# Issuing the first four expert weight units ahead of the last modulation store on the load queue

## The edit

The first four units of the expert loads (gate and up weights of both experts of pair 0) are issued after the rows of ln1 and ahead of the store of modulation block 2, the rows ctx2 and lat2, and the late loads. The list from which places are dealt out is changed in the same way.

```diff
+AHEAD_OF_ROWS = 4
+
+
 def early_units(l):
     return [("early", l, ch) for ch in range(CH)] if l < DEPTH else []
 
@@ def loads_of(l):
     loads = early_units(0) if l == 0 else []
     loads += [("win", u) for u in range(IN_UNITS)] + early_units(l + 1)
     loads += [("mod", b, ch) for b in range(1, MOD_BLOCKS) for ch in range(CH)]
-    loads += [("wout", u) for u in range(OUT_UNITS)] + [("rows", n) for n in ROW_FILLS]
-    return loads + EXPERT_LOADS
+    loads += [("wout", u) for u in range(OUT_UNITS)] + [("rows", n) for n in ROW_FILLS[:2]]
+    loads += EXPERT_LOADS[:AHEAD_OF_ROWS] + [("rows", n) for n in ROW_FILLS[2:]]
+    return loads + EXPERT_LOADS[AHEAD_OF_ROWS:]
 
@@ block.sync
                 store_rows(l, 1)
                 load_rows(l, "gate1")
                 load_rows(l, "ln1")
+                for unit in EXPERT_LOADS[:AHEAD_OF_ROWS]:
+                    load(l, unit)
                 store_rows(l, 2)
                 load_rows(l, "ctx2")
                 load_rows(l, "lat2")
                 load_late(l)
-                for unit in EXPERT_LOADS:
+                for unit in EXPERT_LOADS[AHEAD_OF_ROWS:]:
```

## The computation

```python
def modulation(cond, w_mod, b_mod):
    m = jax.nn.silu(cond) @ w_mod + b_mod
    return jnp.split(m[:, None, :], 6, axis=-1)   # shift1, scale1, gate1, shift2, scale2, gate2

def post_norm_residual(x, y, gate, w, b):
    return layer_norm(ALPHA * x + gate * y, w, b)

def channel_sublayer(x, shift, scale, gate, p):
    h = x * (1 + scale) + shift
    y = hier_moe(h, p['router_group'], p['router_expert'], p['exp_w_gate'], p['exp_w_up'], p['exp_w_down'])
    return post_norm_residual(x, y, gate, p['ln2_w'], p['ln2_b'])
...
    y = merge_mixers(na_o, ret_o, ret_g, diff_o, p, lam_init)    # ends in mix @ w_out
    x = post_norm_residual(x, y, gate1, p['ln1_w'], p['ln1_b'])
    x = channel_sublayer(x, shift2, scale2, gate2, p)
```

## Baseline

| What | Value |
|---|---|
| Median of three runs | 1090.65 us (1088.41, 1090.65, 1091.98) |
| Span of the profiled execution | 1085.6 us |
| Granted TensorE clock, mean | 0.991 |
| PE busy | 1033.9 us (95%) |
| DVE busy | 428.1 us (39%) |
| HBM traffic | 333.60 MB read, 28.25 MB written, 333 GB/s over the span |
| Load queue waiting for PE L1308 (output projection) | 66.2 us, 8 times |
| Load queue waiting for mod_rows to land | 13.4 us, 4 times |
| DVE L2606 waiting for the rows (ring<-mod_rows) | 13.0 us, 2 times |

### Its profile

The page is one execution under the profiler, slowest core; times in us unless marked ns, Lnnn a source line. Parts: engine busy times, 40 slices in busy tenths (PEclk is TensorE's granted clock), DMA queues, the critical chain, the costliest instruction groups (busy, mean ns, idle before and its releaser), DMA issues.

```text
span 1085.6 us, 16580 instructions
## 1 busy us (share of the span) xinstructions
PE 1033.9 (95%) x6604; PEld 685.8 (63%) x6605; DVE 428.1 (39%) x1034; ACT 233.2 (21%) x562; POOL 184.7 (17%) x190
## 2 busy tenths in 40 slices
PE   8999999999999999999989999999999999998885
PEld 2766877547866665555548577774787666655442
DVE  0034556225874221131164454542587622113117
ACT  0322325120021111111232332432001111111123
POOL 0122502005011111111111200200501111111112
PEclk9999999999989999999999999999999999999998
DMA  8995932698999999999989922226897999999984
GB/s 353 281 291 118 355 144 93 259 372 300 377 357 389 417 420 418 418 418 417 402 286 300 285 78 78 92 84 231 285 423 305 399 418 419 418 418 418 419 354 168
DMA packets 101682, 338.63 MB, mean 312 GB/s; under 512 B 20220, under 2 KB 61260, under 8 KB 69476
## 3 DMA queue, kind: packets, MB, share of 16 engines
q1 hardware_dynamic: 87456, 309.31, 74.0%
q0 software_dynamic: 13280, 25.08, 7.1%
q10 hardware_dynamic: 868, 3.15, 0.7%
HBM read 333.60 MB, written 28.25 MB: 333 GB/s over the span
## 4 chain that ended last, share of the span: by engine, by line
PE 76%; DMA 11%; SPq 7%; DVE 3%; ACT 1%; issue 1%; DVEq 0%; POOLq 0%; ACTq 0%
PE ps L1119 17%; PE ps L1446 14%; PE ps L1112 9%; SPq L959 7%; PE ps L1469 7%; PE ps L1308 5%; PE ps L1050 4%; PE ps L1300 3%; DMA tables<-in_exp_w_down 3%; DMA ring<-in_exp_w_up 3%; DMA arena<-in_exp_w_up 3%; PE ps L1415 2%; DMA ring<-in_w_mod 2%; PE ps L1407 2%; PE ps L1256 1%; PE ps L1232 1%
## 5 line engine op out<-in xcount | busy, mean ns | idle before, releaser
L1119 PE MATMUL ps<-ring,arena 128*128 128x256 f32 x864 | 194.0, 381 | 1.2 <-ACT arena L1788 1.2
L1446 PE MATMUL ps<-ring,arena 128*64 128x256 f32 x1264 | 182.0, 384 | 4.0 <-DMA ring<-in_exp_w_up 2.7
L1119 PEld LDWEIGHTS ps<-ring,arena 128*128 128x128 f32 x864 | 161.4, 190 | 25.3 <-issue 4.7
L1446 PEld LDWEIGHTS ps<-ring,arena 128*64 128x64 f32 x1264 | 111.8, 138 | 51.6 <-issue 7.8
L1112 PE MATMUL ps<-arena,ring 128*128 128x384 f32 x288 | 96.9, 490 | 0.2 <-ACT arena L1793 0.2
L1446 PE MATMUL ps<-arena 128*64 128x256 f32 x528 | 91.1, 381 | 0.1
L1469 PE MATMUL ps<-ring,arena 128*64 128x512 f32 x304 | 79.9, 596 | 4.5 <-DMA ring<-in_exp_w_down 3.6
L2430 DVE TENSOR_TENSOR arena<-arena,ps 128x256 f32<-128x256 f32 x32 | 13.5, 421 | 174.5 <-ACT arena L1863 174.5
L2736 POOL DMA_INDIRECT arena<-token_rows,arena x30 | 30.9, 1029 | 284.6 <-PE ps L1415 215.0
L1112 PEld LDWEIGHTS ps<-arena,ring 128*128 128x128 f32 x288 | 53.3, 190 | 36.1 <-issue 1.8
L2421 DVE COPY arena<-ps 128x512 f32<-128x512 f32 x32 | 22.1, 692 | 117.6 <-PE ps L1415 117.6
(11 more groups left out here) (327 smaller groups left out, 1473.6 us busy)
## 6 DMA issues: line engine op xcount, KB each, us to landing
ring<-in_w_mod SPq DMA_DIRECT2D x46, 1024.0 KB, 7.7
ring<-in_exp_w_gate SPq DMA_DIRECT2D x44, 1024.0 KB, 23.0
ring<-in_exp_w_down SPq DMA_DIRECT2D x39, 1024.0 KB, 23.0
ring<-in_exp_w_up SPq DMA_DIRECT2D x37, 1024.0 KB, 20.9
ring<-in_w_in SPq DMA_DIRECT2D x24, 1024.0 KB, 11.9
arena<-in_exp_w_up SPq DMA_DIRECT2D x19, 1024.0 KB, 23.0
arena<-in_exp_w_gate SPq DMA_DIRECT2D x14, 1024.0 KB, 20.7
arena<-in_exp_w_down SPq DMA_DIRECT2D x13, 1024.0 KB, 28.6
```

The costliest lines, as they stand in the source:

```text
L1119: mm = pe.matmul(out[:, 0:w], hT[:, ch, where * P:(where + 1) * P], unit(l, name)[:, ch, 0:w], start=(ch == 0), stop=(ch == CH - 1))
L1446: mm = pe.matmul(ps[64 * w:64 * w + 64, i % 2, kind * FF:(kind + 1) * FF], xgT[:, ch, w * SLOTS:(w + 1) * SLOTS], weights[:, ch * FF:(ch + ...
```

## A guess before measuring

The prediction took weight traffic to bound the expert stage, with TensorE's releases pacing the load queue. No gain and a stall of about 6 us in each of two layers summed to 12 us: 1102.5 us, predicted as 1102, range 1093 to 1109.

## On the chip

New time over old: 1.0178, so slower.

The changed kernel takes 1109.76 us (median of four runs, 1107.95 to 1111.48) against 1090.58 us before (now a median of four runs): ratio 1.0178, 95% interval 1.0158 to 1.0197, so 17 to 21 us slower. The profiled execution took 1109.22 us, its span is 1107.4 us, its mean granted TensorE clock 0.982.

What follows compares the result with a forecast made beforehand.

Steps and rivals of the forecast that it cites:

- the early weights gain nothing: Load queue before the expert stage: four units issued early only lengthen the later idle gap; no gain in time.
- the store would wait for the 4 MB: Load queue at modulation block 2: the store, behind the units and the gate1 and ln1 rows, waits until about 267 us.
- 9.8 us of transfer: DMA engines ahead of the store: the time 4 MB of expert units take at 429 GB/s.
- the other way that was named: Store and rows pass the backlog, at most 2.7 us later; no TensorE stall, about 1090 us; within 0.3% given 0.11.
- VectorE was to start 9 us later: VectorE's wait for the rows, first layer: start at about 277 us instead of 268.17.
- the 429 GB/s of a later stretch: DMA rate up to 294 us, during the output projection, used to price the 4 MB.
- TensorE has 2.7 us of slack: First layer: VectorE's h2 write ends at 283.0 us and TensorE takes that tile at 285.67.
- the stall passes on to the whole expert stage: After the first h2 tile: TensorE's stall of about 6 us delays its later releases and the whole expert stage.
- the second layer has the same order and a like wait (13.0 us for both), so the sum is 12 us: Both layers: VectorE's waits for the rows total 13.0 us; the second loses like the first, 12 us in all.
- Each stall was taken as 6 us: TensorE at the first h2 tile, running in program order: a stall of about 6 us.
- a matter of one queue: Load queue: the 4 MB go out ahead of the store and start behind the gate1 and ln1 rows; rows delayed.

## Looking back

### Why the prediction was wrong

The main cause of the measured outcome, 1090.58 to 1109.76 us: the four expert units, 4 MB, are served by the DMA engines ahead of a 16 KB store and of the rows that are read back from it. The scale2 and shift2 rows reach VectorE about 10 us late in each layer (10.6 us in the first, 9.7 in the second), TensorE uses up its slack (the time between the end of VectorE's work on a tile and TensorE's turn to take it) and stands still for 7.8 us in one layer and 6.3 us in the other, 14.0 us in all. Right behind the stalls it needs 3.6 us more for the same work because its granted clock has dropped. 14.0 + 3.6 = 17.6 of the 19.2 us measured; the other 1.6 us are not shown to come from the change. With the old order of issue and only the new places, the kernel took 1090.15 us; with two units ahead instead of four it took 1096.40 us, with stalls of 2.7 and 0.9 us.

Point by point:

- That the early weights gain nothing held. The DMA gap ahead of the expert stage, 8 us at 108 GB/s before, became 8 us at 0 GB/s. In each run with units ahead of the rows the time above that of the kernel before was at least the sum of its stalls (6.0 us against 3.6 with two units, 15.6 against 10.7 with the rows on a second queue and the next units held, 30.6 against 25.0 without the hold), so no gain from the early weights shows in any of them.
- That the store would wait for the 4 MB held in direction and nearly in size. The prediction counted 9.8 us of transfer; the time from the store to the first row load grew by 10.7 us, from 2.84 to 13.58, so the store did not pass the backlog, as the other way that was named would have it. The rows themselves took 8.1 us, as before (8.3). VectorE was to start 9 us later and started 10.6 us later in the first layer. Part of that is a slip in the sum: store done at about 267 us, 2.8 us to the first row load and 8.3 us to VectorE make 278, not 277, and so a delay of 10 us. And the near size is partly luck, as the 4 MB were priced at the 429 GB/s of a later stretch, while from 252 to 270 us, as the units and the rows ahead of them moved, the rate was 320 GB/s.
- That TensorE has 2.7 us of slack held in the first layer: 10.6 us of delay made a stall of 7.8, and with two units 5.5 us more wait made a stall of 2.7. In the second layer the slack is about 3.4 us, and 9.7 us of delay made a stall of 6.3.
- That the stall passes on to the whole expert stage held: the end moved by the stalls and more.
- The step that failed is the last: "the second layer has the same order and a like wait (13.0 us for both), so the sum is 12 us". The mechanism was right, and this sum was too small in two of its terms. Each stall was taken as 6 us and measured 7.8 and 6.3, 14.0 in all instead of 12; with 278 us instead of 277 the prediction's own terms would have given 7 us each and 14 in all. And the stalls were taken as all that there is to pay; the clock behind them was put at nothing. There eight transposes took 1.97 instead of 1.04 us and twelve matmuls 4.04 instead of 2.76, the granted clock in that window was 0.65, and from the turn of the first tile to the turn of the second TensorE took 18.9 and 18.1 us in the two layers, where it had taken 16.7 in both: 2.2 and 1.4 us more. With the same stall filled by matmuls that nobody reads, the granted clock there stayed at 1.00, the two stretches took 16.75 us each, and the kernel 1104.85 us. So of the 7.3 us between 1102.5 and 1109.76, 2.0 are the size of the stalls, 3.6 the clock right behind them, and 1.7 stay open. In the first layer of the profiled execution 1.2 us were lost in a later stretch of low clock. The kernel before has that stretch too, shorter, and with only the places changed it is as slow in the second layer (its largest group of four matmuls takes 3.76 us in both), with no stall for h2 ahead of it.

The Trainium skill, "TensorE: Matmul & The Clock Gate", section "What's actually happening", has the low clock as the default that activity lifts; the filled stall agrees, with a granted clock of 1.00 against 0.65.

One picture in the prediction was too narrow. It told the delay as a matter of one queue, with the store behind the weights. With the store and the rows on ScalarE's queue instead, the store landed after 6.1 us rather than 13.6, yet the rows took 20.5 us beside eight units in flight, and 13.8 us beside four, with the DMA engines full in both stretches; the kernel took 1121.08 and 1106.04 us. The bytes on the shared engines delay the rows, not the queue alone. The queue has a part of its own: with the next units issued behind the rows on the same queue the rows took 8.1 us, with the same units issued on the other queue while the rows were in flight they took 20.5. Whether the rows could be kept early and the units early at once, in smaller pieces for instance, was not tried.

### What to carry to other kernels

Before a large load is moved ahead of a small store and its read-back, find who waits for the read-back, and how much slack lies between that wait and the busiest engine; here it was 2.7 us, and each unit of 1 MB ahead of the store delayed the rows by about 2.7 us. A thin stretch in the transfer rate is no gain if the places are full soon after in either order. A second queue lets a small store past the units ahead of it, but it also lets the units behind in beside the read-back. When a stall of TensorE is priced, price what runs behind it at the lower clock too, from a row of the same kernel at that clock.

### What the runs showed of the hardware that was not expected

After a stall of 2.69 us the next eight transposes took 1.97 us; after one of 0.91 us they took 1.09, and at the usual clock they take 1.04. And a second queue did not protect a transfer: 2.1 MB of rows needed 20.5 us beside eight 1 MB units on the load queue and 13.8 us beside four. In the load queue itself, with the next units issued behind them, they needed 8.3 us before and 8.1 us with the change.
